# The input projection of a hybrid encoder layer: a turn of its own for the new tokens in a looped program, and new tokens behind the fourth slab in an unrolled one

**Profiler page.** How to read it: one execution, slowest core, us unless ns; L and a number is a source line. 1 busy time by engine, 2 the same in 40 slices (tenths; PEclk the granted TensorE clock), 3 DMA queues, 4 the chain that set the end, 5 groups by cost and what they waited for, 6 DMA issues and landing times. The chain is left out here.

```text
span 4148.5 us, 66354 instructions
## 1 busy us (share of the span) xinstructions
PE 3557.3 (86%) x23227; PEld 2461.3 (59%) x23228; DVE 1572.6 (38%) x2781; ACT 876.1 (21%) x1731; POOL 807.1 (19%) x743
## 2 busy tenths in 40 slices
PE   5799999999968888867888989899469999999970
PEld 1554444444457778757888888555246666556640
DVE  0121121213046655657888888423401111111116
ACT  0021111111011111113444545322101111111111
POOL 0000000000033333324544444100120000000014
PEclk8689998989979999978999999999679999999995
DMA  7311111100112122210000002133447675975448
GB/s 273 137 37 41 56 40 56 40 38 38 44 55 99 66 99 99 82 53 21 15 10 10 5 10 85 44 121 116 172 167 260 242 283 198 396 261 187 146 136 303
DMA packets 228012, 470.76 MB, mean 113 GB/s; under 512 B 22092, under 2 KB 64740, under 8 KB 226932
## 3 DMA queue, kind: packets, MB, share of 16 engines
q1 hardware_dynamic: 169720, 331.01, 22.6%
q10 hardware_dynamic: 45856, 100.48, 6.6%
q0 software_dynamic: 12384, 38.59, 2.8%
HBM read 354.81 MB, written 115.21 MB: 113 GB/s over the span
## 5 line engine op out<-in xcount | busy, mean ns | idle before, releaser
L549 PE MATMUL p_pm<-hT,w_in 128*128 128x512 f32 (+1 forms) x1600 | 627.7, 560 | 8.4 <-ACT hT L444 5.4
L549 PEld LDWEIGHTS p_pm<-hT,w_in 128*128 128x128 f32 x1600 | 314.6, 221 | 319.7 <-issue 316.3
L1593 DVE TENSOR_TENSOR_SCAN a_prod<-a_keep,a_carry 128x516 f32<-128x516 f32 (+1 forms) x276 | 423.6, 1535 | 35.7 <-issue 29.3
L1681 POOL TENSOR_TENSOR a_A<-a_prod,a_beta 128x512 f32<-128x512 f32 (+1 forms) x276 | 344.5, 1252 | 423.9 <-DVE a_prod L1593 322.0
L1449 PE MATMUL a_z<-keysT,a_QZ 128*128 (+2 forms) x2208 | 334.1, 299 | 41.9 <-DVE a_QZ L1640 40.2
L2325 DVE TENSOR_TENSOR e_h_<-e_sg,e_pu 128x128 f32<-128x128 f32 x162 | 46.6, 288 | 830.7 <-PE e_pu L2215 830.7
L1449 PEld LDWEIGHTS a_z<-keysT,a_QZ 128*128 128x128 f32 (+1 forms) x2208 | 293.0, 206 | 47.0 <-issue 28.8
L2215 PE MATMUL e_pg<-e_wg,e_xT 128*64 128x256 f32 x2592 | 302.7, 387 | 16.8 <-DMA e_wu<-in_w_up 14.2
L2227 PE MATMUL e_py<-e_wd,e_hT 128*64 128x512 f32 x1296 | 313.8, 603 | 0.0
L2215 PE MATMUL e_pu<-e_wu,e_xT 128*64 128x128 f32 x5184 | 296.8, 273 | 0.0
L2215 PEld LDWEIGHTS e_pu<-e_wu,e_xT 128*64 128x64 f32 x5184 | 288.7, 137 | 11.5
(11 more groups left out here) (316 smaller groups left out, 4395.2 us busy)
## 6 DMA issues: line engine op xcount, KB each, us to landing
e_wg<-in_w_gate SPq DMA_DIRECT2D x32, 2048.0 KB, 10.0
e_wu<-in_w_up SPq DMA_DIRECT2D x32, 2048.0 KB, 15.5
e_wd<-in_w_down SPq DMA_DIRECT2D x32, 2048.0 KB, 17.3
w_ada<-in_w_ada SPq DMA_DIRECT2D x12, 2048.0 KB, 15.3
y_d<-d_zero SPq DMA_DIRECT2D x16, 1536.0 KB
y_d<-e_y_ ACTq DMA_DIRECT2D x162, 128.0 KB, 4.4
w_in<-in_w_in ACTq DMA_DIRECT2D x8, 1796.0 KB, 9.0
conv_d<-conv_out ACTq DMA_DIRECT2D x48, 256.0 KB, 2.0
```

The costliest lines, as they stand in the source:

```text
L549: mm = nc.tensor.matmul(p_mm[j % BANKS][:, 0:n], w[:, k, col:col + P], hT[:, k, 0:n], start=(k == 0), stop=(k == KT - 1))
L1593: nc.vector.tensor_tensor_scan(flat(prod[a], n), flat(keep[a], n), flat(carry[a], n), 0.0, ALU.mult, ALU.add).then_inc(s_scan[a], 1)
L1681: G_.tensor_tensor(A[a][0:n], prod[a][0:n, :, 1:P + 1], beta[a][0:n], ALU.mult).then_inc(s_a[a], 1)
```

**Old kernel.**

| | before |
|---|---|
| median of three runs | 4147.31 us |
| profiled execution, own time | 4150.26 us |
| its span | 4148.5 us |
| mean granted TensorE clock | 0.909 |
| TensorE busy | 3557.3 us |
| DVE busy | 1572.6 us |
| ScalarE busy | 876.1 us |
| GpSimd busy | 807.1 us |

**Reference program.**

```python
mod = jax.nn.silu(c) @ p['w_ada'] + p['b_ada']          # six rows of 1024, one set per group
h = rms_norm(x, p['g_pre_mix']) * (1 + sc_m) + sh_m
proj = h @ p['w_in']                                    # 1024 x 3592
hist = jnp.concatenate([conv_hist, proj[..., :CONV_CH]], axis=1)
conv = jax.nn.silu(causal_conv(hist, p['conv_w'], t))   # width 4, 1536 channels
```

**Modification.** Only the projection differs, and the semaphores of modulation and projection, which are now cleared and given back behind the projection, with one barrier (`clear_and_free_semaphores`, `all_engine_barrier`).

- There are four turns, all written out. The new tokens are columns 512 to 543 of hT in the fourth. There the 20 channel groups run in two halves of 272 columns, each half in a bank of its own; the convolution's line has three columns of state_conv between prompt and new tokens.
- x goes through a ring of four buffers in the order of the list `order`: four tiles each of slabs 0, 1 and 2, then the new tokens, then the four of slab 3. A load waits until the piece four places ahead of it is transposed.
- The square root and reciprocal per turn are replaced by a power of -0.5 per tile on GpSimd.
- z, beta and g are one stretch of 520 columns, in two groups of 260; v is a group of 512. There are four banks, no bank for beta and g alone, and the second half of z's eviction has a copy of eight columns to bg.
- The transposes of the next slab's tile t stand among the by-token groups of tile t, ahead of its v group; hT's columns of tile t are overwritten when that v group is done.
- Raw has three lines in turn in place of twelve, and each channel's history is a small buffer `past`, copied in and out.

```diff
+        nc.clear_and_free_semaphores(g.early)
+        nc.all_engine_barrier()
...
+    ZH = (g.OFF_QB - g.OFF_Z) // 2
+    WIDE = SLAB + NEW
+    RAW = HIST + SLAB + HIST + NEW
...
+    def pieces(s):
+
+        return ((0, WIDE // 2), (WIDE // 2, WIDE // 2)) if s == LAST else ((0, SLAB),)
+
+    def tiles(s):
+
+        return TT + (s == LAST)
...
+    order = [(s, t) for s in range(SLABS) for t in ([TT] if s == LAST else []) + list(range(TT))]
...
+                for i, (s, t) in enumerate(order):
+                    if i >= 4:
+
+                        sp.wait_ge(s_xt, i - 3)
+                    src = g.x[1] if t == TT else g.x[0][s * SLAB + t * P:s * SLAB + (t + 1) * P, :]
+                    sp.dma_start(x[0:rows_of(t), i % 4, :], src).then_inc(s_x[i % 4], 16)
...
+                    nc.gpsimd.tensor_tensor(rstd[0:n, i:i + 1], sn[0:n, i:i + 1], half[0:n], ALU.pow).then_inc(s_r, 1)
...
+                def take_x(i):
+
+                    s, t = order[i]
+                    n, grp = rows_of(t), int(t == TT)
+                    act.wait_ge(s_xt, i + 1)
+                    if s and not grp:
+
+                        act.wait_ge(s_mm, r_unit(s - 1, t, 2) + 1)
+                    for k in range(KT // 2, KT):
+                        at = grp * 2 * KT + k
+                        last = nc.scalar.activation(hT[:, k, t * P:t * P + n], p_x[:, k, 0:n], ACT.Identity,
+                                                    bias=g.modT[:, at + KT:at + KT + 1], scale=g.modT[:, at:at + 1])
+                    last.then_inc(s_h2, 1)
...
+                        if part == 0:
+                            if before:
+                                act.wait_ge(s_zo[i % 2], before * 16)
+                            nc.scalar.activation(z[0:n, i % 2, 0:ZH], bank[0:n, 0:ZH], ACT.Silu).then_inc(s_ev, 1)
+                        elif part == 1:
+                            nc.scalar.activation(z[0:n, i % 2, ZH:g.ROWS], bank[0:n, 0:g.ROWS - ZH], ACT.Silu)
+                            nc.scalar.copy(g.bg[0:n, tile, :], bank[0:n, g.ROWS - ZH:ZH]).then_inc(s_ev, 1)
+                            act.wait_ge(s_ev, u + 1)
+                            dst = g.z_d[g.SEQ:g.TOK, :] if t == TT else g.z_d[i * P:(i + 1) * P, :]
+                            act.dma_start(dst, z[0:n, i % 2, :]).then_inc(s_zo[i % 2], 16)
...
+                for s in range(SLABS):
+                    nxt = [i for i, st in enumerate(order) if st[0] == s + 1]
+                    for c in range(CT):
+                        take_raw(s, c)
+                        if c:
+                            convolved(s, c - 1)
+                    for j in range(CT, T_GROUPS):
+                        take_qk(s, j)
+                        if j == CT:
+                            convolved(s, CT - 1)
+                        if j - CT < len(nxt):
+                            square(nxt[j - CT])
...
+                    if s + 1 == LAST:
+                        take_x(number[LAST, TT])
+                    for t in range(tiles(s)):
...
+                        if s < LAST:
+                            take_x(number[s + 1, t])
...
+                def by_token(s, t, part):
+
+                    n = rows_of(t)
+                    col, size = ((g.OFF_Z, ZH), (g.OFF_Z + ZH, ZH), (g.OFF_VB, g.ROWS))[part]
+                    out = bank(r_unit(s, t, part))
+                    for k in range(KT):
+                        mm = nc.tensor.matmul(out[0:n, 0:size], hT[:, k, t * P:t * P + n], w[:, k, col:col + size],
+                                              start=(k == 0), stop=(k == KT - 1))
...
+                for s in range(SLABS):
+                    for j in range(T_GROUPS):
+                        by_channel(s, j)
+                    if s + 1 == LAST:
+                        turn_x(number[LAST, TT])
+                    for t in range(tiles(s)):
+                        if t == 0 and s < LAST:
+                            turn_x(number[s + 1, t])
+                        by_token(s, t, 0)
+                        by_token(s, t, 1)
...
+                            for c in range(KTILES):
+                                keys_to_rows(s, c)
+                        elif s < LAST:
+                            turn_x(number[s + 1, t])
+                        by_token(s, t, 2)
+                    if s < LAST:
+                        pe.wait_ge(s_h, number[s + 1, TT - 1] + 1)
+                        pe.wait_ge(s_h2, number[s + 1, TT - 1] + 1)
...
+                    step(nc.vector.tensor_copy(line[:, 0:HIST], past[:, c, :]))
+                    step(nc.vector.tensor_scalar(a, line[:, 0:size], cw[:, c, HIST:HIST + 1], None, ALU.mult))
...
+                for i in range(TT):
+                    prepare(i)
+                for i in range(TT):
+                    normalise(i)
+                for i in range(TT):
+                    take_x(i)
+                for s in range(SLABS):
+                    nxt = [i for i, st in enumerate(order) if st[0] == s + 1]
                     for c in range(CT):
...
+                    for i in nxt:
+                        prepare(i)
+                        normalise(i)
+                    if s + 1 == LAST:
+                        take_x(number[LAST, TT])
...
+                    if s < LAST:
+                        for t in range(TT):
+                            take_x(number[s + 1, t])
```

More of the change, by code:

```diff
@@ new lines, in pieces, with rows_of, first_unit, t_unit @@
+    def pieces(s):
+        return ((0, WIDE // 2), (WIDE // 2, WIDE // 2)) if s == LAST else ((0, SLAB),)
+    def tiles(s):
+        return TT + (s == LAST)
+    def rows_of(t):
+        return NEW if t == TT else P
+    def first_unit(s):
+        return sum(T_GROUPS * len(pieces(i)) + 3 * tiles(i) for i in range(s))
+    def t_unit(s, j, i):
+        return first_unit(s) + j * len(pieces(s)) + i
+    def r_unit(s, t, part):
+        return first_unit(s) + T_GROUPS * len(pieces(s)) + 3 * t + part
@@ L388, in _ @@
                 sp.dma_start(small[HIST:, :], g.ins["conv_w"][0]).then_inc(s_small, 16)
-                def load_x(turn):
-                    grp, rows, tiles, _ = slab_shape(turn)
-                    for t in range(TT):
-                        if not first(turn):
-                            sp.wait_ge(s_xt, turn * TT)
-                        if t < tiles:
-                            src = g.x[1] if grp else g.x[0][bass.ds((turn - 1) * SLAB + t * P, P), :]
-                            sp.dma_start(x[0:rows, t, :], src).then_inc(s_x[t], 16)
@@ new lines, in take_qk @@
+                def take_qk(s, j):
+                    q = (j - CT) % 4
+                    if s or j - CT >= 4:
+                        act.wait_ge(s_qo[q], (2 * s + (j - CT) // 4) * 16)
+                    if s and j - CT < 4:
+                        act.wait_ge(s_kt, s * KTILES)
+                    for i, (a, n) in enumerate(pieces(s)):
+                        u = t_unit(s, j, i)
+                        act.wait_ge(s_mm, u + 1)
+                        nc.scalar.copy(qk[:, q, a:a + n], p_mm[u % BANKS][:, 0:n]).then_inc(s_ev, 1)
+                    act.wait_ge(s_ev, t_unit(s, j, len(pieces(s)) - 1) + 1)
+                    size = sum(n for _, n in pieces(s))
+                    act.dma_start(g.qk_d[j - CT, :, s * SLAB:s * SLAB + size], qk[:, q, 0:size]).then_inc(s_qo[q], 16)
@@ new lines, in turn_x, with bank @@
+                def turn_x(i):
+                    n = rows_of(order[i][1])
+                    pe.wait_ge(s_xn, i + 1)
+                    if i:
+                        pe.wait_ge(s_h, i)
+                        pe.wait_ge(s_h2, i)
+                    for k in range(KT):
+                        last = nc.tensor.transpose(p_x[:, k, 0:n], x[0:n, i % 4, k * P:(k + 1) * P], g.ident[0:n, 0:n])
+                    last.then_inc(s_xt, 1)
+                def bank(u):
+                    if u >= BANKS:
+                        pe.wait_ge(s_ev, u + 1 - BANKS)
+                    return p_mm[u % BANKS]
@@ new lines, in take_x @@
+                def take_x(i):
+                    s, t = order[i]
+                    n, grp = rows_of(t), int(t == TT)
+                    dve.wait_ge(s_xt, i + 1)
+                    if s and not grp:
+                        dve.wait_ge(s_mm, r_unit(s - 1, t, 2) + 1)
+                    for k in range(KT // 2):
+                        at = grp * 2 * KT + k
+                        last = nc.vector.tensor_scalar(hT[:, k, t * P:t * P + n], p_x[:, k, 0:n],
+                                                       g.modT[:, at:at + 1], g.modT[:, at + KT:at + KT + 1], ALU.mult, ALU.add)
+                    last.then_inc(s_h, 1)
```

427 lines of the change are left out of this document (181 added, 246 removed).

**Effect.** Change in run time: -2.7%.

The changed kernel takes 4035.27 us (median, 4029.12 to 4035.33), beside 4143.51 for the kernel before (4139.68 to 4152.99): a ratio of 0.9732, interval 0.9711 to 0.9753. The profiled run took 4035.32 us, with a span of 4033.6; that is 114.9 less than the span before, where the medians differ by 108.2. The forecast was 4043.

What follows compares the result with a forecast made beforehand. TensorE's time in the projection was taken as the bound. Slabs -25.9, start -82.0, end +0.6 and +2.5 make -104.8 us: median 4147.3 to 4042.5, so 4043 us; range 4022 to 4068.

Steps and rivals of the forecast that it cites:

- the five terms that came out low: Slabs 1 to 3 (205.0, 203.5, 217.5 us), the projection's end (7.5 to 10.6) and everything behind it (0).
- the two others: Start of the projection, -82.0 us (first 512-column matmul at 180), and slab 4, 218.8 us.
- The slabs: Projection's four slabs, first matmul to next: 205.0, 203.5, 217.5 and 218.8 us, 844.8 against 870.7 before, -25.9.
- the low clock behind a gap: Slower stretch after a slab boundary: 2.5 us charged for the first slab, 1.0 each later; bounds 0 and 2.7.
- The rival of the straight line: Projection's 260- and 272-column matmuls take 234 and 244 ns, not 218 and 228: +18.8 us, 4062; chance 0.12.
- the one of bare loads: Weight loads not hidden under 260 and 272 columns, 1184 matmuls at 0.107 us: +127 us, 4170; chance 0.03.
- The 17th load: End of slab 2 counted from 0: fifth x piece blocks ScalarE, TensorE idle 9.7 us; 14 us in all, bounds 8 and 18.
- The start: Before the first slab: new tokens' turn goes, preparation uncovered; first 512-column matmul near 180, -82.0 us; bounds 177 to 183.
- The end: Last projection matmul to GpSimd's next stage: 7.5 us, +0.6 for a v copy, +2.5 for clearing and barrier.
- the bound of 1.4: Lower bound for semaphore clearing plus one barrier behind the projection, taken as 2.5 us; upper bound 5.
- GpSimd's masks: Sign of a right forecast: GpSimd's next stage behind the projection starts near 1036.
- Everything behind: Stages behind the projection: nothing changes, 0 us.

Runs made afterwards that it cites:

- the quarters: Fourth slab's columns in four pieces of 136 instead of two of 272, against the changed kernel: 4034.03 us, ratio 0.9721 to the kernel before.
- the second run: Changed kernel measured again without any edit, beside the version with several edits together: 4035.68 us, ratio 0.9725 to the kernel before.
- The experiment: One more all-engine barrier behind the one the change added, against the changed kernel: 4033.63 us (two runs), ratio 0.9727 to the kernel before.
- the second kernel: Changed kernel plus late fifth-piece square, hand-over ahead of v's copy, pipelined start, new tokens' transposes one column group earlier: 4013.56 us, ratio 0.9677 to the kernel before.

**Why the prediction was right.**

No large miss hides behind another: the five terms that came out low add up to 11.6 us and the two others to 1.5, and 2.7 of the 11.6 lie behind the projection, in stages that the change doesn't touch.

*The slabs* were right within 3 us each, and so was the reason: TensorE's time, with the one wait that was forecast, makes this stage. 260 and 272 columns go in proportion (13.88 us from the start of one tile's row to the next; 229.5 ns), as forecast. For the low clock behind a gap 2.5 and three times 1.0 were charged; against 137.57 and 146.91 the columns show 2.15, 0, 1.70 and 0. The rival of the straight line is out by the quarters too, at half the size, and so is the one of bare loads: a load costs its 105 ns only where the matmul is shorter than it. The rule of the Trainium skill that stands beside that rival ("TensorE: Matmul & The Clock Gate", section "Part 3: Packing small matmuls — row/col tiling"), that a load overlaps a running matmul only in other row groups, disagrees with the quarters' 117 ns for a matmul and its load: one behind the other, 115 ns of columns and 105 of load would be 220.

*The three gains* stand apart now. Of the 16.7 us between the first slab's 220.6 and 203.98, the 8-column matmuls make 6.1 at full clock (1.53 a tile, four tiles) and the interleaving 6.6 (9.3 in the second slab). The other 3.9 are not tested by a run, but the rows have about as much: 64 matmuls of 8 columns in a row, at clock 0.83, took 8.60 us, where 64 spread over four tiles cost 6.7, and the boundary behind them took 14.7 us (467.97 to 482.63), where it takes 12.9 behind full groups. The new tokens' columns cost 68.44 before and 146.91 - 137.57 = 9.3 now.

*The 17th load* was the wait that the forecast named, on the engine that it named. The size was a little high: 8.85 us of idle instead of 9.7, for the most part because the load took 3.4 us from its issue to the square, not 4. The clock behind the gap cost 1.4 in this run (1.94 - 1.04 for the transposes, 7.68 instead of 7.18 for the first rows), not 3.3; in the second run, with 9.15 for these rows, it cost 2.9, near what was forecast.

*The start* was 1.4 us late: modulation ended 0.7 later in this run, and the loads came one by one (squares from 159.42 to 166.0, not to 163.6). The same code started at 178.64 to 181.39 us in the nine profiled runs that have it, so the 1.4 lies within the scatter between runs. That the four normalisations stand behind all four squares was seen; what it costs, about 4 us, was not asked.

*The end* is the step that failed: "I take 2.5 for both", the clearing and the barrier, and tail transposes taken as unchanged. Here are the tail's transposes in the kernel before, then its last stores' issue and GpSimd's next stage:

```profile
1133.04 2.72 PE L593 MATMUL p_pm<-ident,tail 128*6 128x128 f32 x12 [0.38 <-DVE tail L664]
```
```profile
1138.01 0.29 ACTq L502 DMA_DIRECT2D out_conv_sample<-x_in  x1
```

and of the changed kernel the issue and the stage:

```profile
1025.14 0.29 ACTq L546 DMA_DIRECT2D out_conv_sample<-x_in  x1
```
```profile
1028.04 0.10 POOL L197 MEMSET minus_half<- 128x8 f32 x1 [295.61 <-ACTq L179]
```

From issue to stage it is 2.19 us before and 2.90 after: clearing and barrier cost 0.7, not 2.5. The experiment puts a bare barrier at 0.33, which leaves some 0.4 for the clearing; the bound of 1.4 was read from a stretch with a barrier in it, from DVE's last copy to SP's first issue, and what else takes time there is not shown. And the tail's transposes take 1.47 instead of 2.72: they run at clock 1.00 (1021.4 to 1022.9) behind rows at 1.00, where they ran at 0.50 (1133 to 1136) behind 8-column matmuls at 0.58. The forecast missed this. The new keys' transposes and the wait for v's copy put the tail's transposes 0.82 us behind the last projection matmuls instead of 0.38, +0.44 where "+0.6" was forecast; with it the end is -0.1. That, and the slabs, are why GpSimd's masks start at 1028.04 and not near 1036.

*Everything behind* was taken as unchanged. It was 2.7 us shorter in the profiled run, all of it in the delta rule and the attention (1477.6 against 1480.8, of which 816.0 against 818.9 in the attention). The same code took 1470.6 to 1481.8 in the other runs, so the scatter between runs is enough to explain it; with one trace of the kernel before, a small effect of the change is not ruled out.

**What to carry to other kernels.**

Count a short matmul as the longer of its columns and its weight load, as the sizes of this stage bear out (128 columns of another stage had 132 ns): gluing 8 or 32 columns to a group that is far over that line makes them nearly free, and splitting a wide group costs little as long as its parts stay above it (+1.6 to +3.3 us here for 640 matmuls more, with parts of 136 columns close to it). Where two pieces share a ring of buffers, look for the engine that waits for the late piece with other work queued behind it; moving the waiting instruction a few places was worth 8.4 us here, without a byte more. Read such edits in their own stage by the trace, since stages that nobody touched scatter by more.

**What was not expected of the hardware.**

A gap of 2.70 us ahead of a slab costs clock in some runs and not in others, at the same place of the same program. These are the first 10 us behind the first and the second boundary, of the changed kernel and of its second run (columns as in the stretches above; the clock is the third number from the end):

```profile
385.40:395.40 10.00, 10.00 (x24) 4.50 (x25) 2.11 (x4) 0.58 (x1) 0.00 (x0) 1.00 0.01 2
587.20:597.20 10.00, 10.00 (x20) 4.35 (x21) 0.46 (x2) 0.58 (x1) 0.00 (x0) 0.83 0.00 0
```
```profile
384.30:394.30 10.00, 10.00 (x20) 4.35 (x21) 0.50 (x2) 0.58 (x1) 0.00 (x0) 0.83 0.01 2
587.80:597.80 10.00, 10.00 (x24) 4.51 (x25) 2.10 (x4) 0.59 (x1) 0.00 (x0) 1.00 0.00 0
```

A granted clock of 0.83 there makes the slab 1.7 us longer (139.27 against 137.57). In the eight profiled runs with these gaps (one of them 2.99) the columns of the second and third slabs, 16 in all, took 137.57 us ten times and 139.27 six times; the fourth slab's, where they are 640 of 272, took 146.91 once and 148.29 to 149.95 five times. Behind gaps of 1.70 us none of six slabs, in two kernels, lost any (137.57, 137.57 and 146.91; in the second kernel the third slab's columns stand in two rows of 130.71 and 7.13). By these counts the shorter gap may be the reason, but with two kernels that is not shown, and what decides at 2.70 us stays open.
